# Router products from centred features, and the residual summed in PSUM, in a two-block transformer kernel

## The edit

- The router products read the centred features and weights that VectorE has multiplied by the norm's gain (`router_g`). The product of the norm's bias with the router weights comes from TensorE (`bw`) and is added to the router's bias; the logits are scaled by the reciprocal root of each token, which is now a column over tokens (`rstd_row`).
- Token rows are made from `h_scaled` (centred features times gain). For the first four feature tiles VectorE adds bias times root ahead of the transposes; for the last four an eight-row product (`bias_rows`) adds it in PSUM. ScalarE scales on eviction, twice: into `h_tok` and into `own_rows`.
- ALPHA times `h` is no longer made by VectorE: `start_sums` multiplies `own_rows` with ALPHA times the identity into the five open PSUM banks. The last pass over these banks is a copy instead of an addition.
- `select_second` stands ahead of the steps' bounds, and the second `slots_out` right behind them. The first gather has its own buffer (`first_rows`), so the second doesn't wait for the first to be turned.
- Clock-holding products are taken out in the router stage; those of the last norm stay. Row stores go out one tile each, and three loads of expert weights are moved.

```diff
+        h_scaled = yT
-        x_rows = h_tok[:, 0, :]
+        x_rows, first_rows = h_tok[:, 0, :], h_tok[:, 1, :]
 @@ SyncE
-                    b, u = tiles[("ht", l, 2, 1)]
-                    sp.wait_ge(full[b], u)
-                    sp.wait_ge(htok_ready, 6 * (l + 1))
-                    for n, (t0, L) in enumerate(TOK):
+                    for n, done in ((0, 4), (2, 8), (1, 12)):
+                        t0, L = TOK[n]
+                        sp.wait_ge(htok_ready, 12 * l + done)
                         sp.dma_start(h_rows[t0:t0 + L, :], h_tok[0:L, n, :]).then_inc(rows_out, 16)
                     sp.wait_ge(rows_in, start * 16 + 16 * (l + 1))
                     expert_load(1, 0)
+                    expert_load(1, 9)
+                    sp.wait_ge(y_done, start + (2 * l + 1))
                     expert_load(1, 3)
+                    sp.wait_ge(loop_full[ROWS[1]], row_use(start, l, 0))
                     expert_load(1, 4)
-                    expert_load(1, 9)
 @@ TensorE
-                hold_clock(begin("va", l, 0), 3)
+                b = begin("bt", l)
+                nc.tensor.transpose(ps[0:8, b, 0:P], gains[:, at:at + 8], ident).then_inc(full[b], 1)
+                b = begin("bw", l)
+                for k in range(KT):
+                    last = nc.tensor.matmul(ps[:, b, 0:36], gains[:, at + k:at + k + 1].broadcast_to([P, P]), router_w[:, k, :],
+                                            start=(k == 0), stop=(k == KT - 1))
                 sum_features(("va", l, 0), sq, ln_sq, 8 * l)
-                hold_clock(begin("ra", l), 12)
+                pe.wait_ge(ln_done, 3 * l + 1)
...
-                                                    router_w[:, k, c0:c0 + 32], hT[:, k, :],
+                                                    router_g[:, k, c0:c0 + 32], hT[:, k, :],
...
+                for n, (t0, L) in enumerate(TOK):
+                    last = nc.tensor.matmul(ps[0:L, b, 4 * n:4 * n + 4], std[0:1, t0:t0 + L], ones[0:1, 0:4], start=True, stop=True)
 @@ turn_tokens
+                    if c == 0:
+                        for k in range(4):
+                            last = nc.tensor.transpose(ps[0:L, b, k * P:(k + 1) * P], h_scaled[:, k, t0:t0 + L], ident)
+                    else:
+                        nc.tensor.matmul(ps[0:L, b, :], std[0:8, t0:t0 + L], bias_rows, start=True, stop=False)
+                        for k in range(4):
+                            last = nc.tensor.matmul(ps[0:L, b, k * P:(k + 1) * P], h_scaled[:, 4 + k, t0:t0 + L], ident,
+                                                    start=False, stop=(k == 3))
+                def start_sums(n):
+                    t0, L = TOK[n]
+                    pe.wait_ge(htok_ready, 12 * l + (4, 12, 8)[n])
+                    for i, p0, p1, b, at in Y_PIECES:
+                        u0, u1 = max(p0, t0), min(p1, t0 + L)
+                        if u0 < u1:
+                            last = nc.tensor.matmul(ps[:, b, at + u0 - p0:at + u1 - p0], own_rows(n)[0:L, i * P:(i + 1) * P],
+                                                    alpha_ident[0:L, u0 - t0:u1 - t0], start=False, stop=False)
...
-                hold_clock(begin("rk", l), 5)
...
+                start_sums(2)
...
                 slots(start, up_use(start, l, -2))
-                hold_clock(begin_l(ROWS[0], row_use(start, l, -1)), 8)
+                start_sums(0)
                 pe.wait_ge(sel_ready, start + (2 * l + 2))
                 slots(start + 1, up_use(start, l, -1))
-                hold_clock(begin_l(ROWS[0], row_use(start, l, -1)), 3)
+                start_sums(1).then_inc(y_done, 1)
 @@ ScalarE
+                    def scaled(a):
+                        for k in range(4 * a, 4 * a + 4):
+                            ins = nc.scalar.activation(h_scaled[:, k, :], src[:, k, :], ACT.Copy, scale=gains[:, at:at + 1])
+                        ins.then_inc(ln_low, 1)
...
+                for n in (0, 2, 1):
                     if n == 1:
                         act.wait_ge(rt_args, l + 1)
                         nc.scalar.activation(rexp[:, :, 0:5], rexp[:, :, 0:5], ACT.Exp).then_inc(rt_exp, 1)
+                    for c in range(2):
+                        b = filled("ht", l, n, c)
+                        nc.scalar.activation(own_rows(n)[0:L, 512 * c:512 * c + 512], ps[0:L, b, :], ACT.Copy, scale=rstd_row[0:L, n:n + 1])\
+                            .then_inc(htok_ready, 1)
+                        copy_out(("ht", l, n, c), h_tok[...], ..., htok_ready, scale=rstd_row[0:L, n:n + 1])
 @@ GpSimd
-                fetch(start)
-                pool.wait_ge(loop_full[ROWS[1]], row_use(start, l, 0))
+                fetch(start, first_rows, 0)
                 fetch(start + 1)
 @@ VectorE
+                    if i == 2:
+                        dve.wait_ge(router_in, 32 * (l + 1))
+                        nc.vector.tensor_tensor(router_g, router_w[:, :, :], gains[:, G0 + 49:G0 + 57].unsqueeze(2).broadcast_to([P, KT, 36]), ALU.mult)
+                        nc.vector.tensor_scalar(alpha_ident, ident, ALPHA, None, ALU.mult)
-                layer_norm(0, hT, G0 + 49, G0 + 57)
+                centre(0, hT)
...
+                nc.vector.tensor_tensor(rows2[:, l, 0:36], rows2[:, l, 0:36], ps[:, b, 0:36], ALU.add)
+                for k in range(4):
+                    ins = nc.vector.scalar_tensor_tensor(out=h_scaled[:, k, :], in0=std[:, :], scalar=gains[:, G0 + 57 + k:G0 + 58 + k],
+                                                         in1=h_scaled[:, k, :], op0=ALU.mult, op1=ALU.add)
...
-                nc.vector.tensor_scalar(yacc[:, :, :], hT[:, :, :], ALPHA, None, ALU.mult)
+                nc.vector.reciprocal(rstd_row[:, 0:2], ps[:, b, 0:8].rearrange("p (n c) -> p n c", n=2)[:, :, 0])
+                nc.vector.reciprocal(rstd_row[0:16, 2:3], ps[0:16, b, 8:9])
...
+                for n, (_, L) in enumerate(TOK):
+                    nc.vector.scalar_tensor_tensor(out=logits[0:L, n, :], in0=ps[0:L, b, 36 * n:36 * n + 36], scalar=rstd_row[0:L, n:n + 1],
+                                                   in1=rows2[0:L, l, 0:36], op0=ALU.mult, op1=ALU.add)
...
                 slots_out(start, up_use(start, l, -1))
+                select_second()
...
                 nc.vector.drain().then_inc(steps_ready, 1)
-                select_second()
+                slots_out(start + 1, up_use(start, l, 0))
...
-                    nc.vector.tensor_tensor(ylong[:, c:c + n], ylong[:, c:c + n], ps[:, Y0 + c // BANK_W, 0:n], ALU.add).then_inc(mix_ready, 1)
+                    nc.vector.tensor_copy(ylong[:, c:c + n], ps[:, Y0 + c // BANK_W, 0:n]).then_inc(mix_ready, 1)
```

More of the change, by code:

```diff
@@ L282, in build @@
         gate_parts = sb("gate_parts", [P, 4], stack=second)
-        row_of = sb("row_of", [P, 1], U32, stack=second)
+        row_of = sb("row_of", [P, 2], U32, stack=second)
         step_group = sb("step_group", [P, MAX_STEPS], I32, stack=second)
@@ L292, in build, with own_rows @@
         up_to = e_out[:, 0:81].rearrange("p (g h) -> p g h", g=9)
+        alpha_ident = e_out[:, 128:128 + P]
+        logit_part = scatter[:, :]
+        def own_rows(n):
+            return z_gate[:, :, :].rearrange("p h t -> p (h t)")[:, 0:DM] if n == 2 else acts[:, 3 * KT * S2 + n * DM:3 * KT * S2 + (n + 1) * DM]
+        bias_rows = x_g[0:8, 4:8, :]
+        router_g = score_area[:, 0:KT * 36].rearrange("p (k c) -> p k c", k=KT)
+        rstd_row = tok[:, :, :].rearrange("p a c -> p (a c)")[:, 60:63]
         FIXED = 8
@@ L388, in build @@
         yacc = yT
+        UP, ROWS, Y0 = 0, (1, 2), 3
+        G_LN = (113, 113 + 81)
         full = [sem(f"psum_full{b}") for b in range(BANKS)]
@@ L765, in build @@
         loop_entry = {}
-        UP, ROWS, Y0 = 0, (1, 2), 3
         def up_use(s, l, nth):
@@ L886, in build @@
             take("mu", l, 0)
+            take("bt", l)
+            take("bw", l)
             take("va", l, 0)
-            for what in ("ra", "rb"):
+            for what in ("ra", "rb", "sc"):
                 take(what, l)
+            rotation[0] = list(range(Y0 + 1))
+            turn[0] = 1
             take("ht", l, 0, 0)
             take("rt", l)
-            for n in range(3):
+            take("ht", l, 0, 1)
+            for n in (2, 1):
                 for c in range(2):
-                    if (n, c) != (0, 0):
-                        take("ht", l, n, c)
+                    take("ht", l, n, c)
+            rotation[0] = list(range(BANKS))
             take("rk", l, bank=UP)
@@ L1462, in _ @@
                 else:
-                    pe.wait_ge(ln_low, 2)
-                    pe.wait_ge(ln_done, 2)
+                    pe.wait_ge(ln_low, 3)
+                    pe.wait_ge(ln_done, 3)
                 def narrow_products(n):
@@ L1740, in _ @@
                 nc.tensor.matmul(ps[:, b, 0:S2], ones[:, :], row_sum, start=True, stop=True).then_inc(full[b], 1)
-                hold_clock(begin("va", l, 0), 3)
```

(80 more changed lines are left out.)

29 lines of the change are left out of this document (23 added, 6 removed).

## What the kernel has to compute

```python
def layer_norm(x, g, b, eps=1e-5):
    mu = jnp.mean(xf, -1, keepdims=True)
    var = jnp.mean(jnp.square(xf - mu), -1, keepdims=True)
    return ((xf - mu) * lax.rsqrt(var + eps) * g + b).astype(x.dtype)

h = layer_norm(DEEPNORM_ALPHA * h + mix, ln1_g[l], ln1_b[l])
# hier_moe, for each token t (a row of h):
grp_prob = softmax(t @ w_grp + b_grp);  g_prob, g_sel = top_k(grp_prob, 1)      # 4 groups
exp_logits = t @ w_rtr + b_rtr                                                  # 32 experts, 8 a group
e_prob, e_sel = top_k(softmax(exp_logits of the group g_sel), 2)
gate = g_prob * e_prob / sum(e_prob)
y = sum over the two experts e of ((silu(t @ w1[e]) * (t @ w3[e])) * gate) @ w2[e]
h = layer_norm(DEEPNORM_ALPHA * h + y, ln2_g[l], ln2_b[l])
```

## Where the time went without the edit

| | us |
|---|---|
| median of 3 runs | 2009.09 (2008.82 to 2010.51) |
| profiled execution, its own time | 2009.72 |
| span of the profiled execution | 2007.6 |
| TensorE busy | 1888.4 (94%) |
| VectorE busy | 998.2 (50%) |
| ScalarE busy | 726.7 (36%) |
| DMA, mean over the span | 198 GB/s |

### One profiled run, no edit

The page is one execution under the profiler, slowest core; times in us unless marked ns, Lnnn a source line. Parts: engine busy times, 40 slices in busy tenths (PEclk is TensorE's granted clock), DMA queues, the critical chain, the costliest instruction groups (busy, mean ns, idle before and its releaser), DMA issues.

```text
span 2007.6 us, 34253 instructions
## 1 busy us (share of the span) xinstructions
PE 1888.4 (94%) x12853; PEld 1498.4 (75%) x12853; DVE 998.2 (50%) x2052; ACT 726.7 (36%) x1178; POOL 707.1 (35%) x552
## 2 busy tenths in 40 slices
PE   7999999999999999999999998878899999989997
PEld 7889989988888989987777875434578678744454
DVE  6663446625554446623774456322238653653332
ACT  5665453435554453432233322212121243222222
POOL 6667758785666758770002100000000030000000
PEclk9999999999999999999999999989999999989999
DMA  8335445554435445537321067999743210789993
GB/s 258 104 121 175 140 145 185 184 189 139 127 105 171 145 145 183 184 123 227 124 87 64 1 243 317 422 421 422 285 159 128 82 64 17 302 332 421 421 420 126
DMA packets 172763, 396.80 MB, mean 198 GB/s; under 512 B 20271, under 2 KB 114882, under 8 KB 147782
## 3 DMA queue, kind: packets, MB, share of 16 engines
q1 hardware_dynamic: 169302, 390.20, 52.6%
q0 software_dynamic: 3312, 4.55, 0.6%
HBM read 398.96 MB, written 3.28 MB: 200 GB/s over the span
## 4 chain that ended last, share of the span: by engine, by line
PE 76%; DVE 6%; DMA 5%; ACT 4%; SPq 3%; issue 2%; DVEq 2%; ACTq 1%; POOL 0%; POOLq 0%
PE ps L1068 11%; PE ps L1069 10%; PE ps L1070 10%; PE ps L1440 10%; PE ps L1834 6%; DMA weight_ring<-in_w 4%; PE ps L1856 3%; SPq L974 3%; PE ps L1611 3%; PE ps L1176 1%; DVEq L2388 1%; PE ps L1867 1%; PE ps L1685 1%; PE ps L1675 1%; PE ps L1683 1%
## 5 line engine op out<-in xcount | busy, mean ns | idle before, releaser
L2338 POOL TENSOR_TENSOR weight_ring<-weight_ring 128x512 fp32r<-128x512 f32 x460 | 634.7, 1414 | 261.4 <-ACT weight_ring L1933 243.7
L1068 PE MATMUL ps<-weight_ring 128*128 128x256 f32 (+1 forms) x1536 | 464.1, 302 | 3.1 <-POOL weight_ring L2338 1.5
L1069 PE MATMUL ps<-acts,weight_ring 128*128 128x256 f32 x1104 | 312.8, 283 | 0.0
L1070 PE MATMUL ps<-weight_ring 128*128 128x256 f32 x1104 | 310.3, 281 | 0.0
L1068 PEld LDWEIGHTS ps<-weight_ring 128*128 128x128 f32 x1536 | 291.5, 190 | 20.5 <-issue 11.3
L1933 ACT ACTIVATE weight_ring<-weight_ring 128x2048 fp32r<-128x2048 f32 x126 | 238.7, 1910 | 135.3 <-PE ps L1070 121.4
L1440 PE MATMUL ps<-acts,weight_ring 128*128 128x272 f32 x896 | 213.5, 397 | 1.5 <-issue 1.5
L1070 PEld LDWEIGHTS ps<-weight_ring 128*128 128x128 f32 x1104 | 211.1, 191 | 0.0
L1069 PEld LDWEIGHTS ps<-acts,weight_ring 128*128 128x128 f32 x1104 | 209.7, 190 | 1.2 <-issue 1.0
L1440 PEld LDWEIGHTS ps<-acts,weight_ring 128*128 128x128 f32 x896 | 171.5, 192 | 39.2 <-issue 4.3
L2366 POOL CAST row_of<-slot_token 128x1 uint32 (+1 forms) x23 | 4.2, 184 | 505.8 <-DVE slot_token L3068 505.8
(11 more groups left out here) (528 smaller groups left out, 3604.6 us busy)
## 6 DMA issues: line engine op xcount, KB each, us to landing
weight_ring<-in_w SPq DMA_DIRECT2D x112, 1024.0 KB, 24.9
weight_ring<-in_w_gate_up SPq DMA_DIRECT2D x44, 1024.0 KB, 5.1
weight_ring<-in_w_in SPq DMA_DIRECT2D x16, 2048.0 KB, 9.1
acts<-in_w SPq DMA_DIRECT2D x32, 1024.0 KB, 24.6
weight_ring<-in_w_down SPq DMA_DIRECT2D x22, 1024.0 KB, 4.9
weight_ring<-in_x_wkv SPq DMA_DIRECT2D x16, 1024.0 KB, 5.5
spare<-in_w SPq DMA_DIRECT2D x16, 1024.0 KB, 26.1
h_area<-in_w SPq DMA_DIRECT2D x16, 1024.0 KB, 23.7
```

The source lines that it names most:

```text
L1068: nc.tensor.matmul(o, wh, xh, start=start, stop=False)
L1069: nc.tensor.matmul(o, wh, xr, start=False, stop=False)
L1070: return nc.tensor.matmul(o, wr, xh, start=False, stop=stop)
L2338: nc.gpsimd.tensor_tensor(r12(w), w, r12(high[:, n % HIGH, part]).bitcast(F32), ALU.subtract).then_inc(rest_ready, 1)
```

## Expected

A chain from norm to first expert step was taken to bound each router layer, ahead of a saturated expert-weight transfer. Gains of 2 x 4.1 = 8.2 us gave 2000.9 us, range 1996 to 2006.

## On the chip

The kernel needs nearly the same time, 0.47% more.

The changed kernel takes 2017.0 us (median of 5 runs, 2015.49 to 2020.44) against 2008.95 us for the kernel before (5 runs, 2007.23 to 2010.51). The ratio is 1.0047 with a 95% interval of 1.0036 to 1.0057: slower by about 8 us, where 8 us less had been forecast. The profiled execution took 2015.49 us (span 2013.5 us), the fastest of the five.

The account below looks back on a forecast made before the run.

Parts of the forecast that it names:

- what bounds the stage: In each router layer, the chain from norm to first expert step holds back the weight transfer; shortening it comes through nearly whole.
- the router: Router stage: without waiting for reciprocal, scaling, gain, bias and ALPHA product, logits come near 1204.1 us, 4.5 us earlier.
- fill places where clock-holding products stood: TensorE, router stage: the residual products take the places of clock-holding products; no time was counted for them.
- top-k and selection "unchanged": After the logits: top-k and selection keep their length, so the first slots move from 1220.50 us to near 1216.
- about 4: Per layer: the first expert product, at 1229.74 us before, starts about 4 us earlier.
- the row stores: After ScalarE's doubled evictions: last store, some 4 us, lands near 1216.5 us, may become the gate, costs about 0.5 us.
- The sum itself: Whole kernel: the gains of both layers add to 2 x 4.1 = 8.2 us.
- way to the other side: First expert step: TensorE at its lower level doubles 7.07 us of products; with late stores, 2015 us; chance of slower 0.07.
- nothing to 0.5 us: Second gather: its own buffer removes a 1.69 us wait, but VectorE's hidden product follows, so gain is nothing to 0.5 us.

## Looking back

### Why the prediction was wrong

**Main cause.** The change puts ALPHA times the normed rows into the open PSUM banks by 28 narrow float32 matmuls per layer (each two passes) between the products that rank an expert's tokens and the first expert step. On TensorE they took 12.6 us in each layer, at a granted clock of 0.50, and nothing hid them: TensorE ran without a gap from the products that zero these banks (1213.01 us) to the first expert product (1232.20 us), with the two slot products, which pick the tokens of the first two steps, between the sums. With the sums left out in the second layer alone (and two holding groups back in their places), that layer's first expert product started 5.0 us earlier and the profiled execution took 2009.28 us instead of 2015.49, though its ten runs spread over 13 us around a median of 2015.39 us. With products of this shape and number put into the kernel before, two of the three groups in place of holding groups and nothing else of the change, it took 2015.64 us instead of 2009.01.

**Right: what bounds the stage.** The prediction said that the chain from the norm to the first expert step holds back a saturated transfer of weights, so that its length comes through in the total. It did, with the sign turned: the first expert product came 3.1 and 3.2 us later, the loads into freed slots 3.4 and 3.6 us later, the end of the expert steps 4.7 and 3.1 us later, in the two layers.

**Right: the router.** Logits were forecast 4.5 us earlier, by taking the reciprocal, scaling, gain and ALPHA operations out of the way. Measured from the row-sum product, the first product after the mixer, they came after 10.61 instead of 15.97 us, 5.4 us earlier, in both layers.

**Wrong step: that the residual products "fill places where clock-holding products stood".** They were counted as costless. The products that hold the clock are unread. The group of 8 filled the wait for VectorE's second selection; the group of 3 took 1.56 us ahead of the turning of the gathered rows. In the place of that group of 3 the sum of 12 products took 5.46 us, and the first gather's rows, there at 1225.05 us, were turned at 1230.36. The sum of the 16-token tile stood ahead of the first slot product where nothing had been; that product came 26.74 us after the row-sum product (26.78 before), so all that the router had gained was gone by then. With this sum moved behind it, it came after 23.53 us. The trace of before had the warning: TensorE waited only 1.88 us between the zeroing products and the first slot product in the first layer, and 0.40 us in the second, and the sum put there takes 3.52 us.

**Wrong, smaller: top-k and selection "unchanged".** VectorE waited 1.92 us in the first layer and 3.10 us in the second for the exponential, which now stands behind eight evictions of ScalarE, four of them into the new copy of the rows. In the second layer the turning of the rows ahead of them was slower too: granted 0.57 from 1748 to 1752 us, eight passes took 2.08 us instead of 1.16. Counted from the row-sum product the first selection was ready 3.3 and 1.5 us earlier than before, not 5.4. So even with the sums left out, the first expert product of the second layer came only 1.7 us earlier than before, where about 4 had been forecast.

**Wrong, hidden here: the row stores.** They were priced at some 4 us, landing near 1216.5 us, and 0.5 us in all. With the sums moved behind the slot products the last store was issued at 1212.82 us, and the first gather waited for the stores until 1218.93, about 1.6 us longer than for its row numbers. In the changed kernel itself this didn't show, as the row numbers came later still (1220.34 us).

**The sum itself.** Its terms don't quite add up: 1199.46 + 1.8 + 0.5 + 0.5 + 1.5 gives logits at 1203.8 us and not 1204.1, a last copy near 1212 with 4 us more gives 1216 and not 1216.5, and the 4.1 us per layer are "about 4" with a small share of the second buffer's "nothing to 0.5". None of this is near the size of the miss.

**Half right: the clock.** The prediction's way to the other side was 2015 us, with TensorE at its lower level; the number came near (2017.0 us), but by luck: it was priced as the first expert products at half speed. Those took 7.39 us instead of 7.07. The lower level fell on the sums, whose first 16 passes took 3.59 us at 0.50 and 1.95 us in an execution where the level was the higher one. Putting the group of 5 holding products back did not cure it (2017.8 us), though in the second layer it brought the first expert product 2.4 us forward, with the first sum and part of the second at the higher level. In the Trainium skill, "TensorE: Matmul & The Clock Gate", Part 1, "What's actually happening", one reads that "the default state is throttled, and activity releases the throttle". The kernel before without its holding groups agrees with that: with idle stretches of up to 5.54 us it lost 8.4 us. The changed kernel does not follow it so plainly: busy for every microsecond from 1222 to 1232, its TensorE was still granted 0.50.

**Not refuted: "nothing to 0.5 us" for the second row buffer.** In the changed kernel the 1.69 us wait for the second gather is gone, and from the first expert product to the turning of its hidden part it takes 8.6 us instead of 10.1 (8.7 instead of 9.95 in layer 2), so that the second step starts only 1.5 us late in both layers. But that can't be credited to the buffer: TensorE came to the first expert product over 3 us late, with the second gather issued 3.3 and 2.7 us earlier behind the row-sum product. With the sums left out in the second layer, and the buffer still there, TensorE waited 1.69 us for the second gather again, and the hidden part was turned 11.5 us after the first expert product, 47.95 us after the row-sum product (48.08 before). The loads into freed slots wait for the first step's products, and they set the stage.

**Not a cause by themselves: the moved loads.** With the three loads moved alone, the kernel before took 2009.26 us instead of 2007.64 (ratio 1.0006, 0.9996 to 1.0016). What they cost behind the sums was not measured.

**Open.** Why the clock stays down through the sums was not settled. Moved behind the second slot product, 40 of the passes took 6.86 us instead of 9.24, as the clock rose within them, and the kernel took 2014.8 us; narrow passes in the kernel before were granted 1.00 in layer 1 and 0.50 in layer 2. The changed kernel and its relatives also spread by 5 to 13 us from run to run, where the kernel before spreads by 3 to 6; in the trace of the kernel with the group of 5 put back, TensorE was at 0.50 in the turning products of the first layer too, and the first expert product came another 4 us later. How often that happens can't be told from one profile per kernel, but the longer runs are those with the lower mean granted clock: in the ten runs without the sums of the second layer, 0.976 to 0.978 under 2010 us and 0.967 to 0.972 over 2014 us. The holding groups of 3 and 12 products ahead of the square sum and the router products were never put back into the changed kernel, so how much of its median their removal costs, beside the sums, stays open.

### What to carry to other kernels

Products that only hold the clock are not free room: what replaces them has a consumer behind it, so compare its duration, at the lower clock level as well, with the wait that they filled. When work moves from an idle engine to the one at the end of the chain, sum what that engine does from the last release to the first consumer; here 19.2 us without a gap turned logits 5.4 us early into a first expert product 3 us late. And check the wait of each engine's next consumer, since a gain at the head of a chain lasts only to the next wait of another engine.

### What the runs showed of the hardware

- Narrow float32 products are costly beyond their columns: 16 passes with 16 rows and at most 16 columns took 3.59 us at a granted clock of 0.50 (and 1.95 us at 1.00), nearly as much as 16 passes with 128 rows (3.78 us at 0.50). Their weight loads took 328 ns each with 16 rows and 333 ns with 128 rows at 0.50, and 187 ns with 16 rows at the higher level. From 1222 to 1232 us of the changed kernel weight loads were busy 9.83 of 10 us.
- TensorE without any idle time can stay at 1.2 GHz for over 10 us: busy 10.00 of 10.00 us from 1222 to 1232, granted 0.50. There it rose again where the products of 512 columns began (0.94 from 1232 to 1240 us); in other executions it rose while narrow products ran (0.84 from 1225 to 1229 us with the sums moved, 1.00 from 1228 to 1232 us with narrow products in the kernel before).
